# Two weight-splitting subtractions before the MLP: from GpSimd to VectorE

### What is the reference?

```python
mod = einsum('bd,ldk->lbk', silu(c), w_ada) + b_ada
shift1, scale1, gate1, shift2, scale2, gate2 = split(mod[0], 6)
h = rms_norm(x, norm_mix) * (1 + scale1) + shift1
y = differential_attention(h, ...) # ends in  o @ w_o
x = x + gate1 * y
h = rms_norm(x, norm_mlp) * (1 + scale2) + shift2
x = x + gate2 * (square(relu(h @ w1)) @ w2) # w1: 1024 x 4096, w2: 4096 x 1024
```

### What does the change do?

GpSimd's two subtractions go. VectorE forms `w1_lo` behind tile 0's norm, ahead of tile 1's first residual, and `w2_lo` as its last instruction in `mix`.

```diff
@@ gpsimd, mix
-                pool.wait_ge(ahead.w1hi_ok, 1)
-                nc.gpsimd.tensor_tensor(ahead.w1_lo[0][:], ahead.w1_raw[:, 0], f32(ahead.w1_hi[0][:]), ALU.subtract
-                                        ).then_inc(ahead.w1lo_ok, 1)
-                pool.wait_ge(ahead.w2hi_ok, 1)
-                nc.gpsimd.tensor_tensor(ahead.w2_lo[0][:], ahead.w2_raw[:, 0], f32(ahead.w2_hi[0][:]), ALU.subtract
-                                        ).then_inc(ahead.w2lo_ok, 1)
@@ vector, mix
+                def mlp_lo(hi_ok, lo, raw, hi, lo_ok):
+                    dve.wait_ge(hi_ok, 1)
+                    nc.vector.tensor_tensor(lo[0][:], raw[:, 0], f32(hi[0][:]), ALU.subtract).then_inc(lo_ok, 1)
+
                 for n in range(2):
                     residual(0, n)
                 normed(0)
+                mlp_lo(ahead.w1hi_ok, ahead.w1_lo, ahead.w1_raw, ahead.w1_hi, ahead.w1lo_ok)
                 residual(1, 0)
                 modulated(0)
                 residual(1, 1)
                 normed(1)
                 for half in range(2):
                     modulated_lo(0, half)
                 modulated(1)
                 for half in range(2):
                     modulated_lo(1, half)
+                mlp_lo(ahead.w2hi_ok, ahead.w2_lo, ahead.w2_raw, ahead.w2_hi, ahead.w2lo_ok)
```

### What did one profiled run look like?

One profiled execution on the slowest core, in us unless ns is written; L12 is line 12 of the kernel. 1 busy time (PEld: TensorE's weight loads), 2 busy tenths in 40 slices (PEclk: granted clock), 3 DMA queues, 4 the chain that ended last, 5 costly groups with the idle time before them and its releaser, 6 DMA issues. The chain is left out here.

```text
span 862.5 us, 10659 instructions; the slowest of 8 cores (849.4 to 862.5 us)
## 1 busy us (share of the span) xinstructions
PE 792.8 (92%) x4049; PEld 644.7 (75%) x4049; DVE 455.9 (53%) x896; ACT 338.1 (39%) x578; POOL 44.9 (5%) x35
## 2 busy tenths in 40 slices
PE   3949899999999999999999867999996899999998
PEld 3747688887788988888887524665675899999997
DVE  2436887535546856302000266887857555555554
ACT  1416766432224431013111162657754544444441
POOL 0023110000000000000000000000225000000000
PEclk9999999999999999999999997999999999999999
DMA  8974774384342986411177585889752476666621
GB/s 218 273 217 156 232 244 135 98 244 124 96 147 74 273 265 193 147 49 50 49 123 103 189 228 204 294 260 303 243 162 111 127 215 185 188 181 190 193 91 49
DMA packets 113463, 149.31 MB, mean 173 GB/s; under 512 B 8340, under 2 KB 87253, under 8 KB 111317
## 3 DMA queue, kind: packets, MB, share of 16 engines
q1 hardware_dynamic: 109344, 135.30, 53.5%
q0 software_dynamic: 3264, 12.58, 4.2%
q10 hardware_dynamic: 806, 0.77, 0.4%
HBM read 129.55 MB, written 19.08 MB: 172 GB/s over the span
## 5 line engine op out<-in xcount | busy, mean ns | idle before, releaser
L842 PE MATMUL ps_p<-w_hi,h_hi 128*128 128x512 f32 x544 | 219.5, 403 | 3.0 <-ACT done L563 1.5
L842 PE MATMUL ps_p<-w_hi,h_lo 128*128 128x512 f32 x544 | 213.3, 392 | 0.0
L842 PE MATMUL ps_p<-w_lo,h_hi 128*128 128x512 f32 x544 | 212.9, 391 | 0.0
L842 PEld LDWEIGHTS ps_p<-w_hi,h_hi 128*128 128x128 f32 x544 | 106.9, 197 | 23.6 <-ACT done L563 1.9
L842 PEld LDWEIGHTS ps_p<-w_hi,h_lo 128*128 128x128 f32 x544 | 106.8, 196 | 20.9
L842 PEld LDWEIGHTS ps_p<-w_lo,h_hi 128*128 128x128 f32 x544 | 107.2, 197 | 18.9
L563 ACT COPY done<-ps_p 128x512 f32<-128x512 f32 x32 | 18.6, 587 | 149.2 <-PE ps_p L842 101.0
L1743 PE MATMUL ps_h<-h_hi,w_hi 128*128 128x256 f32 x256 | 71.8, 280 | 1.2 <-PEq L1395 1.2
L1705 DVE TENSOR_TENSOR w_lo<-w_raw,w_hi 128x2048 fp32r<-128x2048 f32 x15 | 34.4, 2294 | 71.3 <-ACT w_hi L1673 71.3
L1743 PE MATMUL ps_h<-h_lo,w_hi 128*128 128x256 f32 x256 | 71.7, 280 | 0.0
L1743 PE MATMUL ps_h<-h_hi,w_lo 128*128 128x256 f32 x256 | 71.7, 280 | 0.0
(11 more groups left out here) (165 smaller groups left out, 1194.9 us busy)
## 6 DMA issues: line engine op xcount, KB each, us to landing
w_raw<-in_mlp_w SPq DMA_DIRECT2D x32, 1024.0 KB, 8.0
ada_late<-in_w_ada SPq DMA_DIRECT2D x16, 1024.0 KB, 6.2
bias<-bias_row SPq DMA_DIRECT2D x8, 2048.0 KB, 13.5
ada_early<-in_w_ada SPq DMA_DIRECT2D x8, 1024.0 KB, 15.6
k_t<-done SPq DMA_DIRECT2D x32, 256.0 KB, 3.1
v<-done SPq DMA_DIRECT2D x32, 256.0 KB, 2.5
k_keys<-k_t SPq DMA_DIRECT2D x32, 256.0 KB, 5.7
v_keys<-v SPq DMA_DIRECT2D x32, 256.0 KB, 7.8
```

Of the source, the lines that this page charges most:

```text
L842: mm = nc.tensor.matmul(ps[u.n % 4][:], h[:, d, tokens], w[:, d], start=(d == 0 and k == 0), stop=(d == DB - 1 and k == 2))
```

### What were the times without the change?

| | us |
|---|---|
| time, median of 3 (865.10 to 883.86) | 867.02 |
| the profiled execution's own time | 864.5 |
| span of its slowest core, core 4 (of the 8: 849.4 to 862.5) | 862.5 |
| TensorE busy in the span | 792.8 |
| VectorE, ScalarE, GpSimd busy | 455.9, 338.1, 44.9 |
| GpSimd's two subtractions, L1411 and L1414 | 653.94 to 663.50 |
| last output matmul of `mix` ahead of the first transposes ends | 660.31 |
| first matmul of `mlp` | 680.02 |

### What happened to the run time?

Run time stayed within half a per cent, down by 0.46%.

The changed kernel takes 861.27 us (median of 12, 858.24 to 880.73); the kernel before, on the same chips, 872.52 us (median of 12, 863.43 to 951.03). Both medians contain executions in which one die had a lower clock, more of them before than after, so their difference of 11.25 us is not the change's; the ratio leaves such executions out and is 0.9954, 95% interval 0.9937 to 0.9972. So the change makes the kernel faster by about 4.0 us; the interval excludes no change, and the gain is well under 2%. The profiled execution took 859.88 us, its slowest core, core 1, a span of 858.1 us (before 862.5).

The account below looks back on a forecast made before the run. Between output projection and MLP, VectorE's chain of residual, norm and low halves was taken to set the pace while TensorE waits; -6.6 us from the adds and +2.3 for w2's subtraction gave -4.3, so 862.8 us, range 859.5 to 866.3.

Parts of the forecast that it names:

- The main cause: Tile 0's residual: GpSimd's subtractions hinder VectorE's two adds (3.38 and 4.31 us); without them the adds lose together 6.3 us.
- Waits absorb w1's subtraction: Ahead of tile 1's residual: VectorE's waits for TensorE, about 0.7 and 2.0 us, absorb the first subtraction's 2.29 us.
- The sum: From tile 0's residual to the MLP: -6.6 + 2.3 = -4.3 us, predicted 862.8 us.
- The second subtraction is wholly exposed: End of the block: the MLP's first matmul waits for the block to end, so w2's subtraction adds its 2.29 us.
- TensorE may lose 1 or 2 us more to a lower clock ahead of the MLP: Ahead of the MLP: TensorE idles some 3 us and may lose 1 or 2 us more to a lower clock.
- The way to slower: Tile 0's adds stay slow from the weight loads, both subtractions are added: 871.6 us; slower by over 2% had chance 0.01.

### Why was the prediction right in its cause, and which step of it failed?

The kernel is faster because VectorE's adds are no longer held beside GpSimd, which is worth 6.22 us; 1.95 us of it are lost again behind that. This cause and the total came as forecast. The step that failed says where the first subtraction would hide, and a gain that the forecast did not count made up for it.

**The main cause: right.** The forecast was that GpSimd's two subtractions hindered VectorE's residual adds, and that moving them would bring the adds from 3.38 and 4.31 us to 0.69. The changed kernel's adds took 0.69 us each, and tile 0's transposes started 6.22 us earlier after the residual's begin (5.14 for 11.36 us). With GpSimd's subtractions put back beside the change, the adds took 3.34 and 4.31 us again and the kernel was 0.5% slower than before. With GpSimd only started later in the old kernel, the adds took 0.69 us and two of the instructions that came next, one of them on a single column, took 3.93 and 4.42 us instead of 0.16 and 0.75. So the time came from VectorE being held until GpSimd's instruction ends. The Trainium skill, "SBUF — State Buffer", section "Who interferes with whom", describes this as an exclusive lock on a shared port pair; the one-column add held for 3.93 us agrees.

**"Waits absorb w1's subtraction": this step failed.** The forecast was that VectorE's waits for TensorE, 0.74 and 2.04 us, would swallow the 2.28 us of the first subtraction. But those waits existed because TensorE ran tile 0's transposes and the nine matmuls behind them at the lower clock after 6.06 us of idling (0.50 of full speed granted). The change takes the idling away, the clock granted there is 1.00, and so the waits go by themselves: in the old kernel with that idle time filled by small matmuls, 0.67 us of the 2.78 was left. Against that kernel, the second product of tile 1 with the gate came 4.59 instead of 3.21 us behind the transposes: 1.38 of the 2.28 us are exposed. Only where the adds stayed slow, in the kernel where GpSimd subtracts beside VectorE, did the subtraction vanish, with 0.70 us of waiting left.

**The sum: right, partly by luck.** Forecast were -6.6 us up to tile 1's last residual, +2.3 us behind it, -4.3 us in all and 862.8 us. Split at the same place, the measured terms are -7.0 and +2.8 us. The stretch from tile 0's first product with the gate to the MLP's first matmul fell from 25.01 to 20.74 us, -4.27; the ratio is 0.9954 (0.9937 to 0.9972), about -4.0 us, and the time 861.27 us. On the two cores compared, nothing ahead of that stretch or behind it moved by more than 0.2 us. The total survived the failed step because the idle time had a second price, for which the forecast's sum has no term: filling it alone made the old kernel faster by 0.3% (ratio 0.9969, 0.9947 to 0.999) and the part behind the transposes 2.2 us shorter. The terms as measured, from the start of the residual to the MLP: -6.22 (adds), -2.21 (clock behind the wait), +1.38 (w1 exposed), +2.28 (w2, its whole length), and +0.50 left over, -4.27 in all. The leftover fits tile 1's transposes, which on the core that ended last took 1.97 us at the lower clock, after a new wait of 2.97 us, for 1.09 at the higher: on the five cores of the same execution where they took 1.09 to 1.40 us, the stretch is 20.15 to 20.17 us.

**"The second subtraction is wholly exposed": right.** With it moved behind the block's end, the MLP began 2.03 us earlier, of the 2.28 that it takes, and the ratio to the old kernel was 0.9916 (0.9894 to 0.9938).

**"TensorE may lose 1 or 2 us more to a lower clock ahead of the MLP": half right.** In the profiled execution of the changed kernel, four of eight cores began the MLP with matmuls of 0.41 us instead of 0.28. Three of them did so after 3.37 us of waiting, and took 184.9 to 185.0 us from there to the end, where the core that ended last, after 2.36 us of waiting and with matmuls of 0.28 us, took 182.3. The forecast left this out of its sum.

**The way to slower: ruled out.** That the adds were slow from the loads of the MLP's weights, would stay slow, and the kernel would reach 871.6 us did not happen: the same loads were issued in the changed kernel, with adds of 0.69 us, and in the old kernel no DMA moved data (share 0.00 from 660 to 667 us) while the second add was held until 664.06.

### What carries over to other kernels?

When an instruction of VectorE takes several times as long as its equals in the same profile, ask first whether it was held: look at what GpSimd runs until the moment it ends. The changed kernel has such a row left. VectorE forms the low half of `o` in several subtractions of one shape; beside the last one GpSimd subtracts too, and it takes 2.87 us for 0.68:

```profile
647.19 0.68 DVE L1497 TENSOR_TENSOR o_lo<-o_all,o_hi 128x512 fp32r<-128x512 f32 x1
...
649.59 2.87 DVE L1497 TENSOR_TENSOR o_lo<-o_all,o_hi 128x512 fp32r<-128x512 f32 x1
```

```profile
648.76 3.15 POOL L1407 TENSOR_TENSOR wo_lo<-wo_raw,wo_hi 128x1024 fp32r<-128x1024 f32 x1 [3.83 <-ACT wo_hi L1414]
```

The longer one ends 0.55 us behind GpSimd's, and TensorE waits 1.20 us for it; what would be gained there was not tested.

Where GpSimd was only started later, the time was lost at another victim (7.4 us for 6.3), so weigh who is on the critical path before giving work to the idle engine. Before a wait is counted on to hide new work, ask what made the wait: if the change removes the cause, here idle time and the lower clock after it, the hiding place goes too.

### What was not expected of the hardware?

A VectorE add of one column with both inputs in SBUF was held 3.93 us by a GpSimd subtraction of 2048 columns; the profile shows this as busy time of the add, not as a wait. GpSimd hardly suffers: its second subtraction took 4.98 us where an add of 512 columns ended 0.59 us into it, and 4.49 where an add of one column did so after 0.07. That the 0.5 us are the time of the longer add is a reading, not tested.

The granted clock after waits of similar length differed from core to core of one execution: tile 1's transposes came after 2.95 to 2.99 us of waiting on all eight cores of the changed kernel, and took 1.09 us on four of them and 1.40 to 1.97 on the others.
